# The mixer's norms and block 2's residual moved into the second down phase, and three operations of each mixer unit reordered

### What does this kernel compute?

```python
def layer(x, c, h0, conv0, S0, starts_sequence, lb, p):
    ...
    h = modulate(rms_norm(x, ln_ffn1_pre), sh1, sc1)
    x = x + 0.5 * g1 * rms_norm(swiglu(h, ffn1_w_gate, ffn1_w_up, ffn1_w_down), ln_ffn1_post)
    h = modulate(rms_norm(x, ln_mix_pre), shm, scm)
    proj = h @ w_in
    ...
    u_lru, y_lru, q, f_raw, v, g = jnp.split(proj, splits, axis=-1)
    u_conv, conv_new = causal_conv(u_lru, conv0, lru_conv_w, lru_conv_b)
    hs, h_new = rg_lru(u_conv, h0, lru_w_a, lru_b_a, lru_w_x, lru_b_x, lru_lambda, starts_sequence)
    o_lru = hs.astype(x.dtype) * jax.nn.gelu(y_lru, approximate=True)
    o_hg, S_new = hgrn2(q, f_raw, v, g, lb, S0, hg_norm_w)
    mix = jnp.concatenate([o_lru, o_hg.astype(x.dtype)], axis=-1) @ w_out
    x = x + gm * rms_norm(mix, ln_mix_post)
    h = modulate(rms_norm(x, ln_ffn2_pre), sh2, sc2)
    x = x + 0.5 * g2 * rms_norm(swiglu(h, ffn2_w_gate, ffn2_w_up, ffn2_w_down), ln_ffn2_post)
    return x, ...
```

### Which lines change?

In the down phase of p = 1 all groups of block 2 now come before those of block 3, so each takes a visit to w_down of its own: 16 visits, before 12. The squares for the norms of blocks 0 and 1 are made two chunks to a group in the groups 0 to 3, their sums follow at group 4, and the 16 scaled inputs are made four to a group in the groups 5 to 8. The residual of block 2 is added in the groups 9 to 11. The residual of block 3 is added in the units 1 to 4, two chunks each. In each unit TensorE's order o, v, hst, q becomes v, o, q, hst. ScalarE evicts u (ub) ahead of the copy of the states (Sb).

```diff
@@ -208,11 +208,12 @@
...
 F1_NORM, F1_SQ = 10, 16
+NEXT_SUM = (8, 4, 8)
 NSUM = 28
 PLAIN = [(g // 2, g % 2) for g in range(16)]
-SPLIT = PLAIN[:8] + [(dc, 0) for dc in range(4, 8)] + [(dc, 1) for dc in range(4, 8)]
+SPLIT = [(dc, 0) for dc in range(8)] + [(dc, 1) for dc in range(8)]
 GROUPS = (PLAIN, SPLIT, PLAIN)
-VISITS = (0, 8, 20)
+VISITS = (0, 8, 24)
@@ -566,10 +567,17 @@
...
+def next_chunks(p, g):
+    if p == 1:
+        return range(2 * g, 2 * g + 2) if g < 4 else ()
+    return (g,) if g < 8 else ()
 def sums_of(p, g):
     dc, bi = GROUPS[p][g]
-    return [(("own", bi), dc)] + ([(("next", b), g) for b in range(2)] if g < 8 else [])
+    return [(("own", bi), dc)] + [(("next", b), c) for c in next_chunks(p, g) for b in range(2)]
@@ -621,12 +629,12 @@
...
     k.n_dve.tmp += 1
+    r = i // 8
     if i % 8 == 0:
-        dve.wait_ge(k.act_rstd, i // 8 + 1)
+        dve.wait_ge(k.act_rstd, r + 1)
     if i % 2 in k.n_dve.tmp_free:
         dve.wait_ge(*k.n_dve.tmp_free[i % 2])
-    r = i // 8
-    dve.scalar_tensor_tensor(k.tmp[i % 2][:], in0, col, k.rstd[r % len(k.rstd)][:], ALU.mult,
+    dve.scalar_tensor_tensor(k.tmp[i % 2][:], in0, col, k.rstd[r % 2][:], ALU.mult,
                              ALU.mult).then_inc(k.dve_tmp, 1)
@@ -730,7 +738,7 @@
...
                 gpsimd_last(k, j - (NJ - LAST_B - 2))
-        for dc in range(LAST_B if p == 3 else 0, 8):
+        for dc in range(LAST_B if p == 3 else 0, 12 if p == 1 else 8):
             if p == 3:
@@ -743,8 +751,8 @@
...
-    dc = v if v < 8 else v - 4
-    groups = 2 * v + 2 if p != 1 or v < 4 else v + 5
+    dc = v % 8
+    groups = 2 * v + 2 if p != 1 else v + 1
     for q, (lo, hi) in enumerate(DPARTS):
@@ -925,10 +933,10 @@
...
         g = 0
-        for dc in range(8):
+        for dc in range(12 if p == 1 else 8):
             wd = [tensor_ring(k, ("down", p, dc, lo)) for lo, hi in DPARTS]
-            for bi in range(1 if p == 1 and dc >= 4 else 2):
-                last = bi == 1 or (p == 1 and dc >= 4)
+            for bi in range(1 if p == 1 else 2):
+                last = bi == 1 or p == 1
                 tensor_down_group(k, p, g, wd, last)
@@ -936,10 +944,12 @@
...
-                if g == 8:
+                if g == NEXT_SUM[p]:
                     pe.wait_ge(k.act_silu, 44 * (p + 1))
...
                         tensor_sum(k, p, ("next", b), k.pb[b])
+                if p == 1 and g == 8:
+                    tensor_down_sum(k, 1, 0)
                 if g == 15:
@@ -962,7 +972,7 @@
...
     else:
-        pe.wait_ge(k.act_dsq, 32 * p + (3 * (g - 2) if g < 10 else g + 14) + 1)
+        pe.wait_ge(k.act_dsq, squares_until(p, g - 2))
     for j in range(NJ):
@@ -970,9 +980,14 @@
...
+def squares_until(p, g):
+    return 32 * p + sum(len(sums_of(p, i)) for i in range(g)) + 1
 def tensor_deferred(k, d):
-    wd = [tensor_ring(k, ("down", 1, 8 + d, lo)) for lo, hi in DPARTS]
+    wd = [tensor_ring(k, ("down", 1, 12 + d, lo)) for lo, hi in DPARTS]
     tensor_down_group(k, 1, 12 + d, wd, True)
@@ -1122,20 +1137,12 @@
...
-def scalar_shifts(k, count):
-    for i in range(count):
-        scalar_shift(k, 1, k.hT[k.n_act.tmp // 8 % 2], k.n_act.tmp % 8, k.n_act.tmp)
-        k.n_act.tmp += 1
 def scalar_entry(k):
-    scalar_shifts(k, 3)
+    k.n_act.tmp += 8
     scalar_down(k, 1, 12)
...
     scalar_lf(k, 0)
-    scalar_shifts(k, 2)
     scalar_down(k, 1, 13)
@@ -1143,9 +1150,6 @@
...
     scalar_vtok(k, 0)
-    scalar_rstd(k, k.pb[4], 7, k.pe_dsum)
-    scalar_shifts(k, 2)
-    k.n_act.tmp += 16
@@ -1195,27 +1199,36 @@
...
+def shift_chunks(p, g):
+    if p == 1:
+        return range(4 * (g - 5), 4 * (g - 4)) if 5 <= g < 9 else ()
+    return range(3 * (g - 10), min(16, 3 * (g - 9))) if g >= 10 else ()
 def scalar_next_half(k, fi, half, g):
...
     l, b0 = NEXT[fi, half]
-    first = 8 if p == 1 else 9
-    if g < 8:
+    first = 4 if p == 1 else 9
+    if g == 0:
         for b in range(2):
-            if g == 0:
-                act.wait_ge(*((k.ld_x[2 + b], 16) if p == 0 else (k.dve_x, 16) if p == 1 else (k.m["xadd"], 32)))
-            scalar_sum_square(k, p, ("next", b), g, k.x[:, b0 + b, g, :])
-    elif g == first:
+            act.wait_ge(*((k.ld_x[2 + b], 16) if p == 0 else (k.dve_x, 16) if p == 1 else (k.m["xadd"], 32)))
+    for c in next_chunks(p, g):
+        for b in range(2):
+            scalar_sum_square(k, p, ("next", b), c, k.x[:, b0 + b, c, :])
+    if g == first:
         for b in range(2):
             scalar_rstd(k, k.pb[b], 4 * p + 1 + b, k.pe_dsum)
-    elif g > first:
-        if g == first + 1:
-            act.wait_ge(k.pe_up, 44 * (p + 1))
-        for i in range(3 * (g - first - 1), min(16, 3 * (g - first))):
-            scalar_shift(k, l, k.hT[i // 8], i % 8, k.n_act.tmp)
-            k.n_act.tmp += 1
+    if g == first + 1:
+        act.wait_ge(k.pe_up, 44 * (p + 1))
+    for i in shift_chunks(p, g):
+        scalar_shift(k, l, k.hT[i // 8], i % 8, k.n_act.tmp)
+        k.n_act.tmp += 1
+    if p == 1 and g == 8:
+        scalar_rstd(k, k.pb[4], 7, k.pe_dsum)
@@ -1284,13 +1297,14 @@
...
                     vector_sum(k, p, which, c)
-                if g == 8:
+                if g == NEXT_SUM[p]:
                     k.n_dve.tmp_free = {}
-                first = 9 if p == 1 else 10
-                for i in range(3 * (g - first), min(16, 3 * (g - first + 1))) if g >= first else ():
+                for i in shift_chunks(p, g):
                     vector_scaled(k, ln, b0 + i // 8, i % 8)
...
                         vector_sample_end(k, 1)
+                if p == 1 and g >= 9:
+                    vector_ffn_residual(k, 2, range(3 * (g - 9), min(8, 3 * (g - 8))))
             if p == 2:
@@ -1682,11 +1696,11 @@
 def gpsimd_prompt(k):
-    gpsimd_down(k, 1, 8)
+    gpsimd_down(k, 1, 12)
     gpsimd_in(k, "f", 0, 12)
-    gpsimd_down(k, 1, 9)
+    gpsimd_down(k, 1, 13)
     gpsimd_in(k, "u", 0, 0)
-    gpsimd_down(k, 1, 10)
+    gpsimd_down(k, 1, 14)
     for i in range(NU + 3):
@@ -1697,7 +1711,7 @@
...
         if i == 0:
-            gpsimd_down(k, 1, 11)
+            gpsimd_down(k, 1, 15)
         if 0 <= i + 1 < NU:
@@ -1725,20 +1739,19 @@
...
     tensor_deferred(k, 0)
-    tensor_down_sum(k, 1, 0)
     tensor_f(k, 0)
...
     for i in range(NU + 3):
+        if 0 <= i < NU:
+            tensor_v(k, i)
         if 0 <= i - 1 < NU:
...
         if 0 <= i < NU:
-            tensor_v(k, i)
+            tensor_q(k, i)
         if 0 <= i - 1 < NU:
             tensor_hst(k, i - 1)
-        if 0 <= i < NU:
-            tensor_q(k, i)
         if has_wout(i):
@@ -2012,11 +2025,13 @@
...
             scalar_rstd(k, k.pb[7], 8, k.pe_dsum)
+            k.n_act.tmp += 8
         if 0 <= i - 1 < NU:
             scalar_a(k, i - 1)
-            scalar_Sb(k, i - 1)
         if 0 <= i < NU:
             scalar_ub(k, i)
+        if 0 <= i - 1 < NU:
+            scalar_Sb(k, i - 1)
         q, chunks = scale_chunks(i)
@@ -2291,8 +2306,7 @@
-RESIDUAL = {1: ((2, range(4, 6)),), 2: ((2, range(6, 8)), (3, range(0, 1))), 3: ((3, range(1, 4)),),
-            4: ((3, range(4, 8)),)}
+RESIDUAL = {i: ((3, range(2 * i - 2, 2 * i)),) for i in range(1, 5)}
@@ -2330,8 +2344,6 @@
...
             vector_state(k, i, 1)
-        if i == 0:
-            vector_ffn_residual(k, 2, range(3, 4))
     for dc in range(8):
@@ -2339,21 +2351,12 @@
...
-def vector_scaled_next(k, chunks):
-    for i in chunks:
-        vector_scaled(k, 1, i // 8, i % 8)
 def vector_entry(k):
     dve, m = k.nc.vector, k.m
-    vector_scaled_next(k, range(9, 12))
     vector_sum(k, 1, ("own", 1), 4)
-    dve.wait_ge(k.pe_down, 28)
     dve.memset(k.cP, 0.0).then_inc(m["zero"], 1)
     dve.memset(k.hst, 0.0).then_inc(m["zero"], 1)
-    vector_scaled_next(k, range(12, 14))
     vector_bc(k, 0)
@@ -2362,8 +2365,6 @@
...
     vector_ktok(k, 0)
-    vector_scaled_next(k, range(14, 16))
-    vector_ffn_residual(k, 2, range(0, 3))
     vector_sum(k, 1, ("own", 1), 7)
@@ -2375,7 +2376,7 @@
...
         if c == 0:
-            k.nc.vector.wait_ge(k.act_y, 28 if blk == 2 else 32)
+            k.nc.vector.wait_ge(k.act_y, 24 if blk == 2 else 32)
         vector_residual(k, blk, c, k.yv[blk - 2][:, c, :], k.G[0])
```

### What does the profiler show before the change?

The page is one execution under the profiler, slowest core; times in us unless marked ns, Lnnn a source line. Parts: engine busy times, 40 slices in busy tenths (PEclk is TensorE's granted clock), DMA queues, the critical chain, the costliest instruction groups (busy, mean ns, idle before and its releaser), DMA issues.

```text
span 1414.2 us, 26141 instructions; the slowest of 8 cores (1408.1 to 1414.2 us)
## 1 busy us (share of the span) xinstructions
PE 1303.5 (92%) x8821; PEld 665.9 (47%) x8821; DVE 682.1 (48%) x1253; ACT 633.7 (45%) x1069; POOL 256.9 (18%) x489
## 2 busy tenths in 40 slices
PE   1799999999999998778998987899999999999997
PEld 0355444444444444334454443344444444444787
DVE  2312112345422247888888888476642345422033
ACT  3311113461121467768988887742223462111122
POOL 2212211112221132111221121111111211121000
PEclk8799999999999999989999998999999999999999
DMA  9978986559997598555786674756975845796112
GB/s 198 150 105 118 177 160 85 70 82 140 141 138 108 75 130 122 74 79 77 100 114 95 94 111 68 101 78 116 201 130 83 122 70 95 161 153 102 27 43 81
DMA packets 91361, 154.63 MB, mean 109 GB/s; under 512 B 10208, under 2 KB 32096, under 8 KB 90080
## 3 DMA queue, kind: packets, MB, share of 16 engines
q0 software_dynamic: 69840, 126.97, 64.2%
q1 hardware_dynamic: 21392, 25.99, 5.9%
HBM read 266.82 MB, written 13.05 MB: 198 GB/s over the span
## 4 chain that ended last, share of the span: by engine, by line
PE 75%; DVE 8%; issue 7%; ACT 6%; DMA 3%; DVEq 0%; ACTq 0%; POOLq 0%
PE pb L896 21%; PE pb L907 21%; PE pb L967 12%; PE pb L789 5%; PE pb L1830 5%; PE pb L1899 3%; DMA ring<-w_ada 3%; DVE tmp L629 2%; PE pb L1887 2%; DVE regC L2490 1%; PE pb L460 1%; DVE regC L2566 1%; ACT regA L607 1%; DVE sg L2422 1%; PE pb L1006 1%
## 5 line engine op out<-in xcount | busy, mean ns | idle before, releaser
L896 PE MATMUL pb<-regA,ring 128*128 128x512 bf16 x1408 | 335.1, 381 | 4.1 <-DVE regA L657 2.7
L907 PE MATMUL pb<-regA,ring 128*128 128x512 bf16 x1408 | 333.6, 380 | 0.3 <-ACT rs L1184 0.3
L1255 DVE TENSOR_TENSOR regC<-sg,pb 128x512 bf16<-128x512 f32 x176 | 120.8, 687 | 390.2 <-PE pb L907 365.1
L1085 ACT ACTIVATE sg<-pb 128x512 f32<-128x512 f32 x176 | 105.0, 597 | 407.2 <-PE pb L896 404.0
L967 PE MATMUL pb<-regC,ring 128*128 128x512 bf16 x1056 | 231.5, 379 | 0.0
L907 PEld LDWEIGHTS pb<-regA,ring 128*128 128x128 bf16 x1408 | 138.0, 98 | 168.1 <-issue 3.2
L896 PEld LDWEIGHTS pb<-regA,ring 128*128 128x128 bf16 x1408 | 131.4, 98 | 153.5 <-issue 8.1
L1830 PE MATMUL pb<-regA,ring 128*128 128x512 bf16 x640 | 157.6, 392 | 2.7 <-ACT sqm L2134 1.4
L967 PEld LDWEIGHTS pb<-regC,ring 128*128 128x128 bf16 x1056 | 102.3, 98 | 121.3
L1830 PEld LDWEIGHTS pb<-regA,ring 128*128 128x128 bf16 x640 | 60.6, 100 | 73.8 <-issue 17.5
L430 POOL DMA_DIRECT2D ring<-w_down x93 | 49.1, 529 | 222.6 <-PE pb L967 123.9
(11 more groups left out here) (276 smaller groups left out, 1551.5 us busy)
## 6 DMA issues: line engine op xcount, KB each, us to landing
ring<-w_in POOLq DMA_DIRECT2D x96, 256.0 KB, 4.8
ring<-w_gate POOLq DMA_DIRECT2D x88, 256.0 KB, 7.1
ring<-w_up POOLq DMA_DIRECT2D x88, 256.0 KB, 6.7
ring<-w_ada POOLq DMA_DIRECT2D x72, 256.0 KB, 7.2
ring<-w_down POOLq DMA_DIRECT2D x62, 256.0 KB, 5.3
ring<-w_out POOLq DMA_DIRECT2D x40, 256.0 KB, 4.7
xT_sb<-xT SPq DMA_DIRECT2D x4, 2048.0 KB, 14.0
ring<-w_down POOLq DMA_DIRECT2D x31, 192.0 KB, 5.5
```

What stands on the lines that cost most here:

```text
L896: mm = pe.matmul(pg[:], wg[:, c, :], k.hT[bi][:, c, :], start=(c == 0), stop=(c == 7))
L907: mm = pe.matmul(pu[:], wu[:, c, :], k.hT[bi][:, c, :], start=(c == 0), stop=(c == 7))
L1085: act.activation(out=k.sg[n % 2][:], in_=k.pb[n % 2][:], func=AF.Silu).then_inc(k.act_silu, 1)
L1255: dve.tensor_tensor(k.actT[bi][:, j, :], k.sg[n % 2][:], k.pb[2 + n % 2][:], ALU.mult).then_inc(k.dve_act, 1)
```

### How fast was the old version?

| what | before |
|---|---|
| median of three runs | 1416.4 us (1414.76 to 1416.4) |
| the profiled execution's own time, and its span | 1415.41 us, 1414.2 us |
| spans of the cores, mean granted clocks | 1408.1 to 1414.2 us, 0.973 to 0.981 |
| TensorE (PE) busy | 1303.5 us, 92% |
| VectorE (DVE) busy | 682.1 us, 48% |
| ScalarE (ACT) busy | 633.7 us, 45% |
| GpSimd (POOL) busy | 256.9 us, 18% |
| chain that ended last: PE, DVE, issue, ACT, DMA | 75%, 8%, 7%, 6%, 3% |

### What happened to the run time?

The kernel now needs 1.2% more time.

| what | before | after |
|---|---|---|
| median | 1416.4 us (1414.76 to 1416.52) | 1433.06 us (1432.09 to 1433.51) |
| ratio after to before, 95% interval | | 1.012 (1.0104 to 1.0136) |
| span of the profiled core | 1414.2 us | 1431.7 us |
| spans of the cores | 1408.1 to 1414.2 us | 1426.0 to 1431.7 us |

The kernel is 16.7 us slower, all cores alike. These lines of the page after give the span, the busy time of the engines, the granted clock in 40 slices (tenths of full speed), and the chain that ended last by engine.

The account below looks back on a forecast made before the run. It took the down phase as bound by TensorE, the first units by VectorE, with little TensorE idle time from unit 6. Terms -8 -3 +11 +1 = +1 us gave 1417.5 us, range 1407 to 1428.

Parts of the forecast that it names:

- sixteen visits to w_down cause no stall: Second down phase: sixteen separate visits instead of twelve need as many bytes per matmul as a stretch at 153 GB/s; no stall.
- the mixer gains 3 us ahead of unit 1, as VectorE has less to do and v fills the wait: Ahead of units 1 to 5: VectorE loses four chunks and seven scalings, most of o's 3.25 us wait goes; -3 us.
- units 1 to 5 gain 8 us: Units 1 to 5: four fewer residual chunks on VectorE (5.8 us), unit 4's clock of 0.84, v filling o's wait; -8 us.
- the projection q comes 4.2 us behind v's start, where it came 2.7 to 3.9 us behind o's, +11 us in ten units: Units 6 to 15: q waits for an out-projection block's square behind o's square, 0.3 to 1.8 us a unit; about +11 us.
- my way to 1409 us: Units 10 to 15: later waits absorb half of the new gap, the strongest way to the other side; 1409 us.
- the gap may drop the clock, 1 to 3 us: Units 6 to 15: the 2 us gap may drop the clock behind it, perhaps 1 to 3 us; +1 in the sum.
- The chances: Whole kernel: 0.35 faster, 0.20 the same, 0.45 slower.

### Why was the prediction wrong?

I forecast 1417.5 us in a range of 1407 to 1428; the kernel took 1433.06 us. The main cause of the outcome, shown: the projection v was put ahead of o (the output of the recurrence) on TensorE, so o ended 1.8 us later, and o's square stood on ScalarE ahead of nearly all that TensorE needed next. With the order of the units put back on TensorE and ScalarE and the rest of the change kept, the kernel took 1410.75 us. With o alone put back ahead of v it took 1414.47 us. With the new order on TensorE kept and o's square moved behind that other work on ScalarE, it took 1409.85 us. (The square's later place was not run with the old order, so what it gains by itself is not known; putting o back, which leaves the square's place alone, took 18.6 of the 22.3 us away.) ScalarE's wait for o in the units 1 to 15 shows it. After (total, times, longest, in us):

```profile
ACT regC L2281 <- PE pb L1997: 21.9, 13, 2.9
```

With the order put back (the same wait, at another line number):

```profile
ACT regC L2280 <- PE pb L1997: 3.7, 8, 1.6
```

The steps that failed are the sizes of four terms, two gains put too large and two losses put too small. The two gains up to unit 5 were put at -8 and -3 us. From the start of the profiled core's span to wx of unit 5 (wx is a small matmul that every unit has once) the kernel gained 4.2 us. The loss in the ten units from 6 to 15, the units with the out projection, was put at +11 us for the gaps and +1 for the clock; together it measured +18.8 us. The stretch behind, where the sum had nothing, took 2.9 us more on the profiled core, and why stays open. These parts make the 17.5 us of the spans where the sum had +1.

- Step "sixteen visits to w_down cause no stall": right. The mixer's first matmul came at 523.71 us, before at 523.42, and TensorE's new waits in the phase were 0.47 and 0.17 us. With the old order of the units and the norms, visits and residual moved, the kernel was 5.4 us faster than before. In that kernel a single wait for a w_down tile stands out, 1.4 us on one core; in the changed kernel the longest is 0.3 us.
- Step "the mixer gains 3 us ahead of unit 1, as VectorE has less to do and v fills the wait": failed. v of unit 1 waited 3.00 us for u's copy where o had waited 3.25 us for the states' copy. The profile after shows ScalarE there: the rstd of block 3 (L601, L603), which waits for the deferred norm sum, then one more operation, then u's copy (L2209).

```profile
554.12 0.69 ACT L601 ACTIVATE rstd<-pb,eps_col 128x512 f32<-128x512 f32 x1 [0.98 <-PE pb L567]
554.90 0.63 ACT L603 ACTIVATE rstd<-rstd 128x512 f32<-128x512 f32 x1
555.43 0.80 ACT L2255 ACTIVATE regC<-regC,dcoef 128x512 f32<-128x512 f32 x1
556.14 0.57 ACT L2209 ACTIVATE regC<-pb 128x512 f32<-128x512 f32 x1
```

In the kernel before the same rstd began at 553.83 us behind the same wait:

```profile
553.83 0.69 ACT L593 ACTIVATE rstd<-pb,eps_col 128x512 f32<-128x512 f32 x1 [0.99 <-PE pb L566]
```

VectorE's work was not what held this point, and moving it off gained nothing there. I had read the wait's releaser, not what had held the releaser.

- Step "units 1 to 5 gain 8 us": the term was too large. From wx of unit 0 to wx of unit 5 the kernel gained 4.5 us, the wait of unit 1 included. With the old order and the moved norms it gained 6.0 us, about the 5.8 us that four residual chunks are by their durations. The rest was to come from the order, which won nothing: o no longer waits, but v and wa (a matmul on the convolved u) do. The waits of TensorE in these units, after (L1921 is wa, for the copy of the convolution; L1900 is v, for u's copy):

```profile
PE pb L1921 <- ACT regC L2303: 12.4, 5, 2.6
PE pb L1900 <- ACT regC L2209: 8.2, 5, 3.0
```

With the order put back (L1997 is o, for the states' copy):

```profile
PE pb L1997 <- ACT regC L2200: 6.6, 3, 3.3
PE pb L1921 <- ACT regC L2302: 3.0, 5, 1.3
```

In iteration 3 after, the wait and its price are seen together:

```profile
605.48 0.58 PE L1921 MATMUL pb<-regC,wabd 128*128 128x512 bf16 x1 [2.58 <-ACT regC L2303]
...
606.29 4.92 PE L1843 MATMUL pb<-regA,ring 128*128 128x512 bf16 x16
```

wa waits 2.58 us, since the copy of the convolution stands behind o's square on ScalarE, and the projections y and f behind it (16 matmuls) take 4.92 us, which take 3.61 at full clock. With o's square moved behind that other work on ScalarE this stretch, from unit 0 to 5, took 101.3 us.

- Step "the projection q comes 4.2 us behind v's start, where it came 2.7 to 3.9 us behind o's, +11 us in ten units": failed in its size. The mechanism was right (q waits for the square of an out-projection block, which stands behind o's square), and so was the gap: 2 us forecast, 1.98 measured, in every one of the ten units. The sum over it was too small. TensorE's waits for that square from wx of unit 5 to wx of unit 15 (total, times, longest) after:

```profile
PE pb L1843 <- ACT sqm L2149: 11.9, 6, 2.0
PE pb L1834 <- ACT sqm L2149: 7.9, 4, 2.0
```

With the order put back:

```profile
PE pb L1843 <- ACT sqm L2148: 1.4, 2, 0.7
...
PE pb L1834 <- ACT sqm L2148: 1.3, 3, 0.7
```

That is 19.8 us against 2.7, or +17.1; the norm sum's own waits, 1.4 us with the order put back, are gone in return. I had compared the distance from o (before) or v (after) to q, and so counted the norm sum, about 0.2 us a unit, as saved; it only moved behind q. (The upper end of my 0.3 to 1.8 us a unit comes from units such as 12, 13 and 15, where o to q was 2.39 us; the 2.66 us that I named give 1.5.) The ten units measured 230.2 us against 210.5: 14.4 us more idle time, where I had 11, and 5.3 us more busy time. That the later waits would absorb half of the gap, my way to 1409 us, did not come about.

- Step "the gap may drop the clock, 1 to 3 us": mis-sized. The clock fell to 0.95 from 0.98, and the busy time of the same matmuls grew by 5.3 us in these ten units. With the out-projection block moved ahead of o's square on ScalarE and nothing else, no gap ahead of q was over 1.3 us, the busy time was back at 187.1 us and the kernel took 1421.16 us.

- The chances leaned the right way, 0.45 for slower, but the range left no room for several terms being off the same way together. By median times the measured parts are -5.4 us for the norms, visits and residual and +22.3 us for the order, 19.7 of these in the ten units (14.4 idle, 5.3 busy).

### What carries over to other kernels?

Before an operation on one engine is made later, list what stands behind its consumer in the consumer engine's program: the whole list gets later, even where its own inputs are ready. Here the new order cost 22.3 us, and moving one ScalarE square from the head of its chain, not the matmuls, brought the kernel back to the time of the old order. When a wait is read as removable, follow what held the releaser: one of the two waits that the change aimed at only passed to another instruction, 3.00 us instead of 3.25.

### What did the runs show of the hardware?

A gap of 1.98 us in each unit, one every 21 to 26 us, was followed in four of the ten units (iterations 7, 8, 11 and 15) by matmuls at the lower of TensorE's two clock levels (2.4 and 1.2 GHz) for a part or all of them: eight out-projection matmuls took 2.92 us in iteration 8, and 1.89 us in iteration 9 behind a gap of the same 1.98 us. Over the ten units the granted clock was 0.95 instead of 0.98. This cost 5.3 us of busy time beside 14.4 us of idle time, more than a quarter of that loss; I had reckoned with +1 us beside +11. What decides in which units the clock falls is not shown.
